# Retention output in a hybrid decoder layer: mean and gate in one VectorE operation, the inverse deviation on ScalarE

**Trace summary.** One profiled execution on the slowest core, in us unless ns is written; L12 is line 12 of the kernel. 1 busy time (PEld: TensorE's weight loads), 2 busy tenths in 40 slices (PEclk: granted clock), 3 DMA queues, 4 the chain that ended last, 5 costly groups with the idle time before them and its releaser, 6 DMA issues. The chain is left out here.

```text
span 5039.8 us, 98425 instructions
## 1 busy us (share of the span) xinstructions
PE 4781.7 (95%) x31390; PEld 4371.3 (87%) x31391; DVE 2411.9 (48%) x4740; ACT 2053.1 (41%) x3890; POOL 484.8 (10%) x423
## 2 busy tenths in 40 slices
PE   6999999999868879989979999999999999999998
PEld 5888888888757657878879999999999999999997
DVE  4000000000078864435557766666666666665654
ACT  4111111111146652222246555555555555555553
POOL 0000000000033320001210000001101111010100
PEclk7999999999979989999979999999999999999999
DMA  3121212121243443344457777666667576665654
GB/s 121 67 81 65 81 65 81 66 79 59 78 146 131 150 158 129 133 161 149 126 171 220 219 215 214 203 205 208 208 190 213 174 223 199 191 204 174 204 172 109
DMA packets 553547, 760.90 MB, mean 151 GB/s; under 512 B 54752, under 2 KB 457696, under 8 KB 547296
## 3 DMA queue, kind: packets, MB, share of 16 engines
q1 hardware_dynamic: 527632, 672.93, 40.8%
q0 software_dynamic: 25808, 86.59, 7.0%
HBM read 612.50 MB, written 146.87 MB: 151 GB/s over the span
## 5 line engine op out<-in xcount | busy, mean ns | idle before, releaser
L2233 DVE TENSOR_TENSOR e_wlo<-e_raw,e_whi 128x512 fp32r<-128x512 f32 x1552 | 1055.7, 688 | 545.4 <-ACT e_whi L2133 529.3
L2360 PE MATMUL e_acc<-e_xhi,e_whi 128*128 128x272 f32 (+6 forms) x4096 | 1183.9, 289 | 4.0 <-DVEq L2288 2.6
L2362 PE MATMUL e_acc<-e_xlo,e_whi 128*128 128x272 f32 (+6 forms) x4096 | 1180.1, 288 | 0.0
L2361 PE MATMUL e_acc<-e_xhi,e_wlo 128*128 128x272 f32 (+6 forms) x4096 | 1178.6, 288 | 0.0
L2133 ACT CAST e_whi<-e_raw 128x512 fp32r<-128x512 f32 x1552 | 952.1, 647 | 199.1 <-DMA e_raw<-in_w_up 165.1
L2360 PEld LDWEIGHTS e_acc<-e_xhi,e_whi 128*128 128x128 f32 x4096 | 775.7, 189 | 4.8 <-issue 3.0
L2361 PEld LDWEIGHTS e_acc<-e_xhi,e_wlo 128*128 128x128 f32 x4096 | 776.7, 190 | 0.0
L2362 PEld LDWEIGHTS e_acc<-e_xlo,e_whi 128*128 128x128 f32 x4096 | 775.0, 189 | 0.0
L253 PE MATMUL p_acc<-p_hi,hT_hi 128*128 128x512 f32 (+1 forms) x1920 | 735.1, 383 | 15.2 <-DVE p_lo L351 15.2
L254 PE MATMUL p_acc<-p_lo,hT_hi 128*128 128x512 f32 (+1 forms) x1920 | 734.9, 383 | 0.0
L255 PE MATMUL p_acc<-p_hi,hT_lo 128*128 128x512 f32 (+1 forms) x1920 | 734.8, 383 | 0.0
(11 more groups left out here) (312 smaller groups left out, 5806.0 us busy)
## 6 DMA issues: line engine op xcount, KB each, us to landing
e_raw<-in_w_up SPq DMA_DIRECT2D x1040, 256.0 KB, 3.2
e_raw<-in_w_down SPq DMA_DIRECT2D x512, 256.0 KB, 4.8
z<-p_z SPq DMA_DIRECT2D x224, 256.0 KB, 2.0
p_raw<-in_w_in SPq DMA_DIRECT2D x112, 256.0 KB, 3.0
b_gates<-z SPq DMA_DIRECT2D x16, 1536.0 KB, 7.1
oT<-x_oT SPq DMA_DIRECT2D x16, 1024.0 KB, 9.6
b_raw<-oT SPq DMA_DIRECT2D x16, 1024.0 KB, 9.6
x_z<-z SPq DMA_DIRECT2D x16, 896.0 KB, 4.5
```

The source lines that it names most:

```text
L2233: dve.tensor_tensor(held(w_lo, u), loaded(u), held(w_hi, u).bitcast(F32), ALU.subtract).then_inc(lo_made.sem, 1)
L2360: pe.matmul(out, whi, hi[:, k, 0:width], start=k == 0, stop=False)
L2361: pe.matmul(out, wlo, hi[:, k, 0:width], start=False, stop=False)
L2362: mm = pe.matmul(out, whi, lo[:, k, 0:width], start=False, stop=k == KD - 1)
```

**Old kernel.**

| what | value |
|---|---|
| time, median of 3 runs | 5036.46 us (5035.58 to 5041.82) |
| span of the profiled execution | 5039.8 us |
| busy in the span: TensorE, VectorE, ScalarE, GpSimd | 95%, 48%, 41%, 10% |
| stretch of ten tiles of the mixers, 1514.7 to 1784.3 us | 269.6 us |
| busy in that stretch: TensorE, VectorE, ScalarE, GpSimd | 228.6, 233.5, 166.9, 107.3 us |
| granted TensorE clock in that stretch | 0.94 of full speed |

**Task.**

```python
def head_layer_norm(t, w):
    mu = jnp.mean(t, axis=-1, keepdims=True)
    tc = t - mu
    var = jnp.mean(tc * tc, axis=-1, keepdims=True)
    return tc * lax.rsqrt(var + EPS) * w.astype(jnp.float32)

o_ret = head_layer_norm(retention(rq, rk, rv), ret_norm_w[l].reshape(RET_HEADS, RET_V_DIM))
o_ret = jax.nn.silu(rg) * o_ret.reshape(B, S, RET_V_W).astype(x.dtype)
```

**Patch.** VectorE's two steps (subtract the mean and multiply by the inverse deviation for each head; then multiply all heads by the gate) become one operation for each head: PSUM minus mean, times gate. ScalarE multiplies each head in place by the inverse deviation. Each head now signals when it is scaled, and TensorE waits for two heads ahead of each half of the turning. VectorE's wait for the gated output ahead of the next gate is gone.

```diff
@@ signals
-            sig("stated", RET_H), sig("aggregated", RET_H), sig("rscaled"), sig("gated"))
+            sig("stated", RET_H), sig("aggregated", RET_H), sig("rscaled"), sig("gated", RET_H))
@@ ScalarE, in step
                 if a:
                     take_queries(a)
                 if b:
+                    for h in range(RET_H):
+                        cols = slice(h * RET_DV, (h + 1) * RET_DV)
+                        act.wait_ge(O.taken.sem, O.taken.after(b.t, h + 1))
+                        act.wait_ge(rstd_steps.sem, rstd_steps.after(b.t + 2))
+                        act.activation(rnorm[:, cols], rnorm[:, cols], ACT.Copy,
+                                       scale=rstd[b.i][:, RR + h:RR + h + 1]).then_inc(gated.sem, 1)
                     take_both(b, NORMS, oT[b.i], 4 * P)
@@ VectorE, in step
                     for h in range(RET_H):
                         cols = slice(h * RET_DV, (h + 1) * RET_DV)
-                        dve.tensor_scalar(rnorm[:, cols], O.ps[:, cols], mva[:, 2 * h:2 * h + 1],
-                                          rstd[b.i][:, RR + h:RR + h + 1],
-                                          ALU.subtract, ALU.mult).then_inc(O.taken.sem, 1)
-                    O.wait_taken(dve, b.t, 0)
-                    dve.wait_ge(gate_made.sem, gate_made.after(b.t))
-                    dve.tensor_tensor(rnorm[:], rnorm[:], gate[b.i][:], ALU.mult).then_inc(gated.sem, 1)
+                        if h == 0:
+                            dve.wait_ge(gate_made.sem, gate_made.after(b.t))
+                        dve.scalar_tensor_tensor(out=rnorm[:, cols], in0=O.ps[:, cols], scalar=mva[:, 2 * h:2 * h + 1],
+                                                 in1=gate[b.i][:, cols], op0=ALU.subtract,
+                                                 op1=ALU.mult).then_inc(O.taken.sem, 1)
...
                     rotate_keys(a)
-                    if b:
-                        dve.wait_ge(gated.sem, gated.after(b.t))
                     make_gate(a)
@@ TensorE, in step
                 if b:
-                    pe.wait_ge(gated.sem, gated.after(b.t))
-                    turn_both(b, NORMS, rnorm, 0)
+                    for n, (region, t, use) in enumerate(both(b, NORMS)):
+                        pe.wait_ge(gated.sem, gated.after(b.t, 2 * n + 2))
+                        turn(region, t, use, cuts(rnorm, 4 * n, 4))
```

**Forecast.** The prediction took a chain through several engines to bound each token-mixer tile: 2.0 us delay less 0.3 us wait, 1.7 to 2.0 us a step, 24 to 28 us over 14 steps, giving 5062 us (5044 to 5079).

**Effect.** Run time went up by 0.63%.

With the change the kernel takes 5071.78 us (5070.32 to 5073.66) against 5037.56 us before (5035.58 to 5041.82): a ratio of 1.0063, with a 95% interval of 1.0051 to 1.0075, or 34 us more. The profiled executions span 5072.0 and 5039.8 us. The whole difference lies in the token mixers. The rows of the tile `mkT` show it: its 128 matmuls are the memory scores, eight for each of the 16 tiles. First the kernel before, then the kernel after; the columns are count, nanoseconds of the shortest, the median and the longest, and start of the first and the last.

A forecast was written before the change was run, and what follows sets the result against it.

The forecast's parts named there:

- The place of the scalings: Token mixers, ScalarE: four scalings behind the query evictions, 1.6 us in all, move TensorE's second four norm turns 2.0 us later.
- VectorE's saving buys nothing: Token mixers: VectorE's branch gets 1.3 to 1.4 us shorter, but the loop gains nothing, since the branches were nearly level.
- The rival that VectorE sets the loop: Token mixers: scalings slip into ScalarE's idle time, 1.35 us in 15 steps come off, about 5016 us; chance of faster 0.09.
- the 0.3 us taken off for TensorE's wait on the probabilities: Token mixers: TensorE waited 0.34 us a tile for GpSimd's probabilities, so 0.3 us is subtracted from the 2.0 us delay.

**Why the forecast of a slowdown was right, and what it mis-sized.**

The main cause of the 34 us: the four scalings, 1.69 us a step, stand on ScalarE behind the query evictions, and TensorE, which works through its list in order, holds back the key, the next memory scores and the turning of the probabilities until the scaled norms are turned. With the scalings moved ahead of the memory output's eviction, and nothing else changed, the kernel takes 5032.89 us instead of 5071.78 us; before the change it took about 5038 us.

**The place of the scalings (right).** The forecast said that the last four turns of the norms would move 2.0 us later and take along all that follows in TensorE's list. Relative to the start of the query eviction the memory scores start 2.15 us later (0.78 us behind it before, 2.93 us after). The scalings were estimated at 1.6 us in all and take 1.69 us, 496 ns each. (The forecast puts their end at 1578.35 us where its own terms add up to 1578.30; the 2.0 us stand either way.) The Trainium skill, "ScalarE: Activation LUTs", "What ACT_TABLE_LOAD costs", gives 280 ns + 0.833 ns a column for an activation with one per-partition operand, and 93 ns of overlap between two of them; by that page I estimate 493 ns each and 1.69 us for four, and the trace agrees.

**VectorE's saving buys nothing (right).** 1.3 to 1.4 us were forecast to be saved and 1.5 us are (3.08 us down to 1.58 us). But scalings added to the old kernel, whose VectorE keeps both its steps, gave the same mixers: from first to last memory scores 439.4 us against 440.7 us with the change, in which VectorE waits for these scores 1.4 us a step longer. With the scalings moved out of the way or left out, VectorE's half is worth 5.5 to 6.0 us over the whole stage: with the scalings moved, steps of the same kind fall from 27.4 to 27.1 us, and the rest is in the first steps and in one more step free of the lower clock. Of these 0.3 us about 0.1 us is a delay of the turning of the probabilities, which is gone; where the other 0.2 us come from was not traced. The rival that VectorE sets the loop would have brought 1.35 us a step, 20 us. The Trainium skill, "Perfetto Trace Analysis", "Optimizing Scalar/DVE Operations", says that moving work from a saturated VectorE to ScalarE may make sense; VectorE was busy 87% of the ten tiles profiled before, and the move costs 34 us in one place on ScalarE's list and gives level time in another (5 us less, and a 95% interval of the ratio, 0.9982 to 1.0001, that just holds 1).

**The term that was mis-sized: the 0.3 us taken off for TensorE's wait on the probabilities.** The forecast made 1.7 to 2.0 us a step of a 2.0 us delay less that wait for the probabilities that GpSimd scales, 24 to 28 us in the 14 steps that also prepare a new tile. The wait was one of weight loads (TensorE loads each block before it turns it), and it fell under memory scores still running, as this step of the kernel before shows:

```profile
1576.79 1.89 PE L1032 MATMUL scores_ps<-mkT,x_mqT 128*128 128x256 f32 x8
...
1578.62 0.85 PEld L1016 LDWEIGHTS t_ps<-ident,x_probs 128*128 128x128 f32 x8 [0.35 <-POOL x_probs L759]
1578.63 1.09 PE L1016 MATMUL t_ps<-ident,x_probs 128*128 128x128 f32 x8
```

The matmuls themselves had stood idle for 0.2 us in ten steps. From the start of the memory scores to the start of this turning it takes 1.72 us at the least and 1.83 us on average in the 14 steps before, so about 0.1 us a step, by this estimate, was there to take off, and not 0.3 us. Steps at the full clock grew from 26.4 us (one step) to 28.5 us (five steps), 2.1 us, which makes 30 us in 14 steps.

**The term that was missing: TensorE's clock.** After the wait for the scalings the memory scores run wholly or in part at 1.2 GHz (a granted clock of 0.53 in one of them) in 9 of 14 steps. These steps are 1.7 us longer than the others, 15 us in all. Before, the lower clock had made 12 of 14 steps 1.0 us longer, by the window scores, and it reached into the first of the other two, which was 0.6 us longer: 13 us in all. The net is about 2 us, which with the 30 us gives about the 31.4 us by which these 14 steps grew (382.5 to 413.9 us). That the idle time matters for this was shown by filling it: with turns of a constant in the wait the memory scores fell from 631 back to 379 ns in the median, and the kernel took 5059.49 us, 12 us less than with the change, although the norms were turned no sooner (1.61 us after the query eviction began, in both). Why the lower clock spares some steps stays open.

**What to carry to other kernels.**

Work moved to a less busy engine is priced by its place in that engine's list: look for what stands behind it there, and which in-order engine waits for the result with other work queued behind it. Here a gap of 2.14 us a step lay a few operations earlier in the same list, and there the same 1.69 us cost nothing. Where a run changes values that steer later work, compare the stage and not the total.

**What the hardware showed beyond the forecast.**

- The lower clock came behind waits of TensorE, but a wait did not bring it each time. Before, it came at the window scores, behind waits of 1.04 to 1.17 and 0.59 us for ScalarE's exponentials, in 12 of 14 steps; after, at the memory scores, behind a wait of 1.65 us, in 9 of 14 steps, while the window scores behind waits of 1.04 and 0.59 us ran at the full clock in all 14 (the state updates behind them did not, once); with the wait of 1.65 us filled, at the window scores again, in 6 of 14.
- At 1.2 GHz eight memory scores took up to 3.6 us instead of 1.89 us, and the sixteen matmuls of a half of the window scores 2.08 us instead of 1.16 us.
- One subtract-and-multiply of 256 columns from PSUM with two per-partition operands took 535 ns; with one per-partition operand and a second tensor from SBUF it took 476 ns.
